# Two hybrid mixers: order of the preparation, norm gains folded, key products inside the pooled slot

**Profiler page.** The page is one execution under the profiler, slowest core; times in us unless marked ns, Lnnn a source line. Parts: engine busy times, 40 slices in busy tenths (PEclk is TensorE's granted clock), DMA queues, the critical chain, the costliest instruction groups (busy, mean ns, idle before and its releaser), DMA issues.

```text
span 1538.4 us, 21975 instructions
## 1 busy us (share of the span) xinstructions
PE 1432.1 (93%) x8233; PEld 1245.3 (81%) x8233; DVE 1093.7 (71%) x1565; ACT 837.3 (54%) x1149; POOL 58.7 (4%) x55
## 2 busy tenths in 40 slices
PE   5997899999999979899999997987999999999997
PEld 5895597999988857799999885876888888888886
DVE  3789755655567676455555777647988988988986
ACT  4444453444445833243334483423877877877875
POOL 0000000000010220000000022000000000000000
PEclk9998799999999979999999997997999999999999
DMA  8543043555554410155555451012988988988983
GB/s 293 192 163 112 27 138 109 166 190 192 192 164 135 155 55 1 58 175 181 190 192 169 131 176 61 1 42 91 407 315 333 357 306 319 375 309 311 383 306 141
DMA packets 163227, 292.95 MB, mean 190 GB/s; under 512 B 6840, under 2 KB 79316, under 8 KB 163028
## 3 DMA queue, kind: packets, MB, share of 16 engines
q1 hardware_dynamic: 162624, 291.28, 54.1%
q10 hardware_dynamic: 532, 0.67, 0.1%
HBM read 290.88 MB, written 1.05 MB: 190 GB/s over the span
## 4 chain that ended last, share of the span: by engine, by line
PE 82%; DVE 13%; ACT 2%; issue 1%; DMA 1%; POOL 1%; SPq 0%; DVEq 0%; ACTq 0%
PE bank L521 23%; PE bank L522 22%; PE bank L523 22%; DVE weights_split L1835 4%; PE bank L1148 2%; DVE arena L2011 2%; PE bank L951 2%; PE bank L960 1%; PE bank L966 1%; PE bank L1221 1%; PE bank L653 1%; PE bank L633 1%; PE bank L983 1%; PE bank L981 1%; DMA weights<-in_w_in_dram 1%
## 5 line engine op out<-in xcount | busy, mean ns | idle before, releaser
L1835 DVE TENSOR_TENSOR weights_split<-weights,weights_split 128x1024 fp32r<-128x1024 f32 (+4 forms) x266 | 305.0, 1188 | 198.4 <-ACT weights_split L1368 198.2
L1368 ACT ACTIVATE weights_split<-weights 128x1024 fp32r<-128x1024 f32 (+4 forms) x266 | 258.7, 1022 | 314.1 <-PE bank L523 312.1
L521 PE MATMUL bank<-features_split,weights_split 128*128 128x256 f32 x912 | 262.4, 288 | 15.0 <-DVE weights_split L1835 8.2
L523 PE MATMUL bank<-features_split,weights_split 128*128 128x256 f32 x912 | 260.3, 285 | 0.0
L522 PE MATMUL bank<-features_split,weights_split 128*128 128x256 f32 x912 | 260.2, 285 | 0.0
L521 PE MATMUL bank<-weights_split,features_split 128*128 128x512 f32 (+3 forms) x560 | 219.2, 391 | 15.7 <-DVE features_split L1842 7.8
L522 PE MATMUL bank<-weights_split,features_split 128*128 128x512 f32 (+3 forms) x560 | 215.0, 384 | 0.0
L523 PE MATMUL bank<-weights_split,features_split 128*128 128x512 f32 (+3 forms) x560 | 214.5, 383 | 0.0
L521 PEld LDWEIGHTS bank<-features_split,weights_split 128*128 128x128 f32 x912 | 177.3, 194 | 18.1 <-DVE weights_split L1835 9.6
L522 PEld LDWEIGHTS bank<-features_split,weights_split 128*128 128x128 f32 x912 | 177.3, 194 | 0.5
L523 PEld LDWEIGHTS bank<-features_split,weights_split 128*128 128x128 f32 x912 | 177.1, 194 | 0.0
(11 more groups left out here) (345 smaller groups left out, 2354.0 us busy)
## 6 DMA issues: line engine op xcount, KB each, us to landing
weights<-in_moe_gate_dram SPq DMA_DIRECT2D x26, 1024.0 KB, 7.0
weights<-in_moe_up_dram SPq DMA_DIRECT2D x24, 1024.0 KB, 6.7
weights<-in_moe_down_dram SPq DMA_DIRECT2D x24, 1024.0 KB, 7.7
weights<-in_w_in_dram SPq DMA_DIRECT2D x20, 1024.0 KB, 5.0
weights<-in_w_up_dram SPq DMA_DIRECT2D x16, 1024.0 KB, 5.2
weights<-in_w_down_dram SPq DMA_DIRECT2D x16, 1024.0 KB, 4.9
weights<-in_w_out_dram SPq DMA_DIRECT2D x12, 1024.0 KB, 4.8
weights<-in_ffn_gate_dram SPq DMA_DIRECT2D x11, 1024.0 KB, 5.0
```

The source lines that it names most:

```text
L521: pe.matmul(ps, lhs(0), rhs(0), start=start, stop=False, skip_group_check=shared)
L523: return pe.matmul(ps, lhs(1), rhs(0), start=False, stop=stop, skip_group_check=shared)
L1368: do(act.activation(split_flat(j)[:, 0, part], raw_flat(j)[:, part], ACT.Copy), "hi", j, b)
L1835: do(dve.tensor_tensor(split_flat(j)[:, 1, part], raw_flat(j)[:, part], split_flat(j)[:, 0, part].bitcast(F32), ALU.subtract), "lo", j)
```

**Starting point.**

| | before |
|---|---|
| time, median of 3 (range) | 1540.77 us (1539.49 to 1541.49) |
| profiled execution: its own time / its span | 1540.47 us / 1538.4 us |
| PE busy | 1432.1 us (93%) |
| DVE busy | 1093.7 us (71%) |
| ACT busy | 837.3 us (54%) |
| mean granted TensorE clock | 0.957 |

**Reference program.**

```python
def hybrid_mixer(h, w_in, ...):
    proj = h @ w_in
    (dn_q, dn_k, dn_v, dn_z, dn_a, dn_b, fx_q, fx_k, fx_v, fx_f, pl_x) = split(proj)
    o_dn = gated_deltanet(dn_q, dn_k, dn_v, dn_z, dn_a, dn_b, ...)
    o_fx = forgetting_attention(fx_q, fx_k, fx_v, fx_f, ...)
    o_pl = pool_mixer(pl_x, ...)
    return concatenate([o_dn, o_fx, o_pl], -1) @ w_out

# gated_deltanet, 6 heads of 64
q, k, v = split(silu(causal_conv(concatenate([q, k, v], -1), conv_w)), 3)
q = l2norm(heads(q)) * 64 ** -0.5
k = l2norm(heads(k))
beta = sigmoid(b)
g = -exp(a_log) * softplus(a + dt_bias)
# per chunk: decay = exp(G_i - G_j); a_mat = strict((k * beta) @ k.T * decay); solve (a_mat + I)
o = rmsnorm_2(o, onorm_g) * silu(heads(z))

# forgetting_attention, 6 heads of 64
q = rmsnorm_2(heads(q), qnorm_g)
k = rmsnorm_2(heads(k), knorm_g)
c = cumsum(log_sigmoid(f + f_bias))
s = (q @ k.T) * 64 ** -0.5 + c_i - c_j
```

**Patch.** The order of `low` against the convolution's taps is changed on VectorE. Gains of the forgetting attention's norms and of the mixer output's norm become columns: the product of the two attention gains scales the copy of the queries out of the bank, and the output gain is applied in the split. Sigmoid of beta is made of an exponential, an addition and a reciprocal. The keys are turned before the value slots instead of after them, four of six banks of key products stand in the middle of the pooled slot, and the splits of the first two wout2 slots stand behind the sixth pass of the heads. The diff is cut to its core; left out are the loading of the gains as rows, their table places and wait counts.

```diff
 def features_out(stage, actT, *name, place=0, midway=lambda: None):
     for c in range(0, shape_of(j)[1], P):
+        if c:
+            midway()
 ...
 # TensorE
     key_query_turned()
+    key_turned()
     tokens_out("fv", HT, HW + 6, 0, (l,), decay_rows)
-    key_turned()
-    features_out("pool", HT, "pool", l)
-    pe.wait_ge(*after("read", "kT", l, 2))
-    for b in range(6):
+    def key_products(b):
+        pe.wait_ge(*after("read", "kT", l, 2))
         ps = open_side("aq", l, b)
 ...
+    def some_products():
+        for b in range(4):
+            key_products(b)
+    features_out("pool", HT, "pool", l, midway=some_products)
+    for b in (4, 5):
+        key_products(b)
 ...
 # ScalarE
     if row == 0:
         do(act.activation(SM[:, 7, 0:6], wide("dn_a_log_2", l, NH), ACT.Exp))
+        do(act.activation(SM[:, 2, 0:12], SM[:, 2, 0:12], ACT.Exp), "beta_exp", l)
 ...
-    if l == 0:
-        for t in range(TT):
-            do(act.activation(X[:, t, :], XN[:, t, :], ACT.Copy, scale=ns(4, "rs")[:, t:t + 1]), "x_final", t)
     high(1)
     conv_silu(0)
     conv_silu(1)
     high(1)
     conv_silu(2)
+    final_rows(0)
 ...
     conv_silu(4)
+    final_rows(1)
 ...
-    do(act.activation(SM[:, 2, 0:12]..., ZAB[:, :, HW + 6:], ACT.Sigmoid), "beta", l)
     softlog(0)
 ...
     do(act.activation(FXSQ[:, :, :], FQ[:, :, :], ACT.Square), "fx_sq", l)
-    for p in range(3):
-        copy_out(KQ[:, p]..., psum("kqT", l, p)[:, :], "kqT", l, p)
     act.wait_ge(*after("read", "cum", l))
     do(act.activation(SM[:, 9, 0:12], SM[:, 8, 0:12], ACT.Exp))
     do(act.activation(SM[:, 10, 0:6], SM[:, 11, 0:6], ACT.Exp), "expg", l)
+    for p in range(3):
+        copy_out(KQ[:, p]..., psum("kqT", l, p)[:, :], "kqT", l, p)
+    for p in range(3):
+        copy_out(KT[:, p]..., psum("kT", l, p)[:, 0:S], "kT", l, p)
     high(1)
 ...
     do(act.activation(DD[:, :, :], DD[:, :, :], ACT.Exp, scale=-1.0), "decay", l)
-    for p in range(3):
-        copy_out(KT[:, p]..., psum("kT", l, p)[:, 0:S], "kT", l, p)
     projected("fv", FV, HW + 6)
-    high(1)
 ...
     softlog(1)
-    high(1)
-    for b in range(3):
-        copy_out(FT[:, 2 * b:2 * b + 2, :], two(psum("fT", l, b)), "fT", l, b)
+    scores_scale = col("fx_qnorm_2", l)
+    copy_out(FT[:, 0:2, :], two(psum("fT", l, 0)), "fT", l, 0, scale=scores_scale)
+    act.wait_ge(*after("filled", "fT", l, 1))
+    do(act.activation(FT[:, 2, :], psum("fT", l, 1)[:, 0:S], ACT.Copy, scale=scores_scale))
+    do(act.activation(FT[:, 3, :], psum("fT", l, 1)[:, S:], ACT.Copy), "read", "fT", l, 1)
+    copy_out(FT[:, 4:6, :], two(psum("fT", l, 2)), "fT", l, 2)
 ...
     def between_heads(s):
 ...
+        if s + EARLY == LEVELS:
+            high(2)
 ...
 # VectorE
     def gate_in(row):
         if row == 0:
-            dve.wait_ge(*after("beta", l))
+            dve.wait_ge(*after("read", "zab", l, 0, 1))
+            do(dve.tensor_scalar(six(SM[:, 2, 0:12]), ZAB[:, :, HW + 6:], -1.0, None, ALU.mult))
 ...
+    low(1)
     dve.wait_ge(*after("read", "rsb", i0))
     conv_in(0)
+    conv_chunk(0)
     low(1)
-    conv_chunk(0)
     conv_chunk(1)
     conv_in(1)
+    conv_chunk(2)
     low(1)
-    conv_chunk(2)
     conv_in(2)
+    conv_chunk(3)
     low(1)
-    conv_chunk(3)
     conv_in(3)
-    low(1)
     conv_chunk(4)
     low(1)
 ...
     head_squares("dn", SQ, 12, 1.0, 24)
+    gate_in(0)
     conv_chunk(7)
     low(1)
     conv_chunk(8)
-    gate_in(0)
     low(1)
+    head_scale("dn", QT3[:, :, 0:2 * HW], HD ** -0.5, 12, 24)
 ...
-    head_scale("dn", QT3[:, :, 0:2 * HW], HD ** -0.5, 12, 24)
+    dve.wait_ge(*after("beta_exp", l))
+    do(dve.tensor_scalar(SM[:, 2, 0:12], SM[:, 2, 0:12], 1.0, None, ALU.add))
+    own()
+    do(dve.reciprocal(SM[:, 2, 0:12], SM[:, 2, 0:12]))
 ...
     gate_out(0)
     low(1)
-    dve.wait_ge(*after("read", "dnT", l, 4))
-    do(dve.tensor_tensor(heads3(BV), heads3(QT3[:, :, 2 * HW:]), bb, ALU.mult), "bv", l)
     dve.wait_ge(*after("filled", "cum", l))
 ...
+    dve.wait_ge(*after("read", "dnT", l, 4))
+    do(dve.tensor_tensor(heads3(BV), heads3(QT3[:, :, 2 * HW:]), bb, ALU.mult), "bv", l)
 ...
     do(dve.tensor_tensor(DD[:, :, :], DD[:, :, :], upper..., ALU.mult))
-    low(1)
-    gate_in(1)
-    dve.wait_ge(*after("filled", "pool", l))
-    do(dve.tensor_tensor(XP[:, :, 16:], psum("pool", l)..., RSBM..., ALU.mult), "read", "pool", l)
     head_scale("fx", FQ, 1.0, 12)
-    own()
-    for i, name in enumerate(("fx_qnorm_2", "fx_knorm_2")):
-        for t in range(TT):
-            v = FQ[:, t, i * HW:(i + 1) * HW].rearrange("p (h c) -> p h c", c=HD)
-            do(dve.tensor_tensor(v, v, wide(name, l, HD)..., ALU.mult), "fx_normed", l)
-    for b in range(6):
+    cdve.also("fx_normed", l)
+    def key_products(b):
         dve.wait_ge(*after("filled", "aq", l, b))
         do(dve.tensor_tensor(AQ[:, 2 * b:2 * b + 2], psum("aq", l, b)..., DD..., ALU.mult), "read", "aq", l, b)
-    low(1)
+    for b in range(4):
+        key_products(b)
+    gate_in(1)
+    for b in (4, 5):
+        key_products(b)
+    dve.wait_ge(*after("filled", "pool", l))
+    do(dve.tensor_tensor(XP[:, :, 16:], psum("pool", l)..., RSBM..., ALU.mult), "read", "pool", l)
     gate_out(1)
 ...
     def between_heads(s):
 ...
+        if s + EARLY == LEVELS:
+            low(2)
 ...
     head_scale("o", O, 1.0, NH)
     own()
-    for t in range(TT):
-        v = h6(O[:, t, :])
-        do(dve.tensor_tensor(v, v, wide("dn_onorm_2", l, HD)..., ALU.mult))
-    own()
     do(dve.tensor_tensor(O[:, :, :], O[:, :, :], ZAB[:, :, 0:HW], ALU.mult), "dn_out", l)
     for b, n in ((0, 2), (1, 1)):
-        split(lambda z: CAT[:, z, 2 * b:2 * b + n, :], psum("dnoT", l, b)..., "read", "dnoT", l, b)
+        ps = psum("dnoT", l, b)...
+        dst = CAT[:, :, 2 * b:2 * b + n, :]
+        do(dve.tensor_scalar(dst[:, 0], ps, col("dn_onorm_2", l), None, ALU.mult))
+        own()
+        do(dve.scalar_tensor_tensor(dst[:, 1], ps, col("dn_onorm_2", l), dst[:, 0].bitcast(F32),
+                                    ALU.mult, ALU.subtract), "read", "dnoT", l, b)
```

More of the change, by code:

```diff
@@ L95 @@
     [("conv_w", 124)],
-    [("conv_b", 4), ("conv_ln_g", 4), ("conv_ln_b", 4), ("pool_scale_2", 4), ("dn_conv_2", 72)],
+    [("conv_b", 4), ("conv_ln_g", 4), ("conv_ln_b", 4), ("pool_scale_2", 4), ("dn_conv_2", 72),
+     ("fx_qnorm_2", LAYERS), ("fx_knorm_2", LAYERS), ("dn_onorm_2", LAYERS)],
 ]
@@ L108 @@
 _at = 0
-for _name, _n in (("norm_final_g", D), ("fx_qnorm_2", LAYERS * HD), ("fx_knorm_2", LAYERS * HD),
-                  ("dn_onorm_2", LAYERS * HD), ("dn_a_log_2", LAYERS * NH), ("dn_dt_bias_2", LAYERS * NH),
+for _name, _n in (("norm_final_g", D), ("dn_a_log_2", LAYERS * NH), ("dn_dt_bias_2", LAYERS * NH),
                   ("fx_f_bias_2", LAYERS * NH)):
@@ L551, in tokens_out, with features_out @@
                     cpe.also("slot", j)
-                def features_out(stage, actT, *name, place=0):
+                def features_out(stage, actT, *name, place=0, midway=lambda: None):
                     j, w = weights(stage)
@@ L659, in pair_outs @@
                     return outs
-                pe.wait_ge(rows_in, 16 * 13)
+                pe.wait_ge(rows_in, 16 * 19)
                 pe.wait_ge(ident_in, 16)
@@ L665, in _ @@
                 at = 0
-                for i, n in enumerate((72, 124, 88)):
+                for i, n in enumerate((72, 124, 94)):
                     mm = pe.transpose(ps[:, at:at + n], GR[0:n, i, :], ident[0:n, 0:n])
@@ L1335, in _ @@
                         src = A[name]
+                        if src.shape[-1] == HD:
+                            for z in range(2):
+                                act.dma_start(GR[at:at + n, i, z * HD:(z + 1) * HD], src).then_inc(rows_in, 16)
+                            at += n
+                            continue
                         if len(src.shape) == 1:
@@ L1548, in softlog, with final_rows @@
                            "softlog", l, row)
+                    def final_rows(t):
+                        if l == 0:
+                            do(act.activation(X[:, t, :], XN[:, t, :], ACT.Copy, scale=ns(4, "rs")[:, t:t + 1]),
+                               "x_final", t)
                     high(1)
                     copy_out(RSBM[:, :], psum("rsb", i0)[:, 0:S], "rsb", i0)
-                    if l == 0:
-                        for t in range(TT):
-                            do(act.activation(X[:, t, :], XN[:, t, :], ACT.Copy, scale=ns(4, "rs")[:, t:t + 1]),
-                               "x_final", t)
                     high(1)
@@ L1580, in _ @@
                     do(act.activation(ZAB[:, :, 0:HW], ZAB[:, :, 0:HW], ACT.Silu), "silu_z", l)
-                    do(act.activation(SM[:, 2, 0:12].rearrange("p (t h) -> p t h", t=2), ZAB[:, :, HW + 6:],
-                                      ACT.Sigmoid), "beta", l)
                     softlog(0)
@@ L1590, in _ @@
```

(45 more changed lines are left out.)

**Predicted.** TensorE was taken to mostly set the pace, waiting for VectorE. Gains of about 14.5 us a layer, less 3 and 3.5 us, left 8 us a layer, 16 us for two: 1525 us, range 1512 to 1537 us.

**Outcome.** Run time stayed within half a per cent, down by 0.27%.

The changed kernel took 1535.89 us (median of 20 runs, 1531.25 to 1539.92) against 1540.72 us of the kernel before (20 runs): a ratio of 0.9973, with a 95% interval of 0.9964 to 0.9982. That is 4.8 us faster where 16 us were forecast, and the range of 1512 to 1537 us holds it only at its slow edge. The execution that was profiled has a span of 1533.8 us and a mean granted clock of 0.959, against 0.957 before.

The account below looks back on a forecast made before the run.

Parts of the forecast that it names:

- TensorE waits for low parts of weights, and leading with them and starting the gates early saves about 5.5 us a layer: Mixer preparation: leading with the low part removes TensorE's 3.5 us wait for VectorE; early gates save perhaps 2 us more.
- The keys, turned earlier, now wait for ScalarE's copies behind a table load, 3 us: Before the value slots: TensorE waits until ScalarE, after a 1.28 us table load, copies the key and query blocks; 3 us lost.
- The two splits placed in the heads cost 3.5 us: In the heads: two splits, about 2.5 us each, precede the last head's probabilities on VectorE, which TensorE awaits; 3.5 us lost.
- The forecast's own worst case: Value-slot stall 6 us, head splits 5 us, pooled slot gains only 7 us: 4 us lost per layer, 1549 us; slower 0.07.
- The first inverse matmul comes 8 us earlier, as gain multiplies and a split leave VectorE's chain: After the pooled slot: 4.9 us of multiplies, 2.5 us of split and part of a 6.0 us wait go, partly overlapping; 8 us.
- Dropping the output gain gives 1 us: At the mixer output: TensorE's 2.2 us wait for VectorE shrinks by an estimated 1 us.

**Why the forecast of 16 us missed: the splits in the heads cost 8 us a layer.**

The change made the kernel 4.8 us faster, 1535.89 against 1540.72 us, where 16 us were forecast. The main cause is where the two splits of the first two slots of the output projection (wout2) were put. On VectorE they stand straight ahead of the last head's probabilities, and TensorE has nothing else to do until these come: it waited 4.74 us there instead of 0.33, and its granted clock from the first chunk's values to the state products was 0.66 instead of 1.00. That stretch grew from 6.73 to 14.97 us, by 8.24 us, in the first mixer and by 8.10 in the second. With those splits made one pass of the heads later on VectorE, behind the probabilities, and nothing else changed, it fell back to 6.74 us, and the kernel took 1521.83 us beside 1538.41 us of the kernel before: 16.6 us faster (a ratio of 0.9893) where the change as it stands is 4.8 us faster (0.9973).

Point by point:

- *TensorE waits for low parts of weights, and leading with them and starting the gates early saves about 5.5 us a layer.* The size came out, in part by luck. From the row scales to the gate sums the first mixer took 45.00 us instead of 50.54, 5.54 us less. TensorE's waits gave 3.9 us of it (6.08 to 2.14): the wait of 3.47 us before the third convolution slot was to go and left 1.29 us, for the reading of a bank. The other 1.6 us is less busy time for the same matmuls, at a granted clock of 1.00 instead of 0.97, which was not forecast.
- *The keys, turned earlier, now wait for ScalarE's copies behind a table load, 3 us.* The mechanism and the wait itself were right (3.1 us, with 1.28 us of table load ahead of the copies), the term was too small: from the gate sums to the decay rows it took 12.90 us instead of 7.33, 5.57 us more. The stretch also took in the keys' own transposes, which stood behind the decay rows before, and its granted clock was 0.87 instead of 1.00. With the keys turned and copied out where they were before the change it was 7.32 us, and the kernel took 1529.33 us, 9.1 us less than the kernel before.
- *The two splits placed in the heads cost 3.5 us.* This is the step that failed. The place was seen, but only part of the 5 us of splits was priced as a wait, and nothing for the clock; it cost 8.24 us, 4.41 us as wait and 3.8 us as work at the lower clock. The forecast's own worst case had 5 us here.
- *The first inverse matmul comes 8 us earlier, as gain multiplies and a split leave VectorE's chain.* From the decay rows to that matmul it took 27.33 us instead of 32.94, 5.61 us less (7.15 in the second mixer, where the pooled slot ran at a granted clock of 1.00 instead of 0.90). GpSimd takes 2.0 us of what was won: the pooled bank is now read after the key products, so GpSimd's window sums run beside the first inverse level, and VectorE's operations on two SBUF operands slow down. With that reading moved behind the second level, the time from the last key products to the first inverse matmul fell from 10.49 to 8.46 us in both mixers.
- *Dropping the output gain gives 1 us.* Right: 1.06 us, and TensorE's wait there fell from 2.2 to 1.2 us.
- Not forecast: from the first inverse matmul to the first chunk's values it took 50.38 us instead of 53.06, 2.7 us less with the same matmuls, at a granted clock of 0.90 instead of 0.85.

Priced as measured, the two costs are 13.8 us for a layer instead of 6.5, and the forecast 8 us a layer become 0.7 (14.5 - 13.8); the traces show 0.84 and 2.69 us. That the winnings of the first mixer came to 14.9 us, near the 14.5 forecast, is luck: the 2.7 us that were not forecast made up for the 2.4 us that the first inverse matmul fell short. Both losses were in what the change added, not in what it removed: with the keys turned behind the value slots again and the splits behind the probabilities, and all the rest of the change kept, the kernel took 1508.24 us, a ratio of 0.9809 (0.9778 to 0.9840) to the kernel before.

The clock's part is read from the same twelve matmuls, the first chunk's outputs: they took 2.82 us after the wait of 4.74 us, and 1.55 us in the kernel before, where TensorE waited 0.33 us. All six such waits of 4.7 us, in the two mixers of the three kernels that kept the splits there, stand in a stretch with a granted clock of 0.65 or 0.66. The wait of 3.1 us at the turned keys is less regular: of eight in four kernels, five stand in a stretch at 0.87 and three in one at 1.00. In the pooled slot's stretch behind it the clock was 1.00 in some mixers and 0.90 or less in others, with and without such a wait, and why is not shown. The Trainium skill, "TensorE: Matmul & The Clock Gate", Part 1, says that "the default state is throttled, and activity releases the throttle"; the traces agree with it behind the waits of 4.7 us, and behind those of 3.1 us in five cases of eight.

**What to carry to other kernels.**

Work moved off one engine's chain has to go where the other engine isn't about to wait: the same 4.6 us of splits cost 8 us ahead of the probabilities, and one pass later they left that stretch at the 6.7 us of the kernel before. Price a new stall of TensorE with the work behind it, not by the wait alone; here 4.4 us more of waiting cost another 3.8 us at the lower clock, and with a wait of 3.1 us the stretch grew by 4.3 to 5.8 us, the moved transposes included. When transposes go through a ring of four banks, check who frees the bank four places back before moving one forward.

**What the runs showed of the hardware.**

GpSimd's adds slowed VectorE's operations on two SBUF operands. In the changed kernel two subtractions of the first inverse level took 2.87 us beside GpSimd's window sums, and 1.75 us when those sums were made to start later. It goes the other way too: one of GpSimd's adds of 64 x 256 took 1.44 us beside VectorE's first inverse level, and the same add 0.73 us when started later. With the two wout2 splits back in the preparation the same is seen on a split: VectorE's timeline of that kernel, and GpSimd's three adds beside the second of its lines (start us, us, instruction):

```profile
532.23 2.36 DVE L1855 TENSOR_TENSOR weights_split<-weights,weights_split 128x1024 fp32r<-128x1024 f32 x2 [0.42 <-ACT weights_split L1382]
...
542.11 4.00 DVE L1855 TENSOR_TENSOR weights_split<-weights,weights_split 128x1024 fp32r<-128x1024 f32 x2 [0.54 <-ACT weights_split L1382]
```

```profile
542.01 5.00 POOL L1808 TENSOR_TENSOR mixer_side<-mixer_side 128x512 f32<-128x512 f32 x3
```

The same split of 128 x 2048 takes 2.36 us alone and 4.00 us beside the adds. The four gain multiplies that the change took out, 4.90 us in the kernel before, ran while GpSimd was adding too; an estimate from the output gain's multiplies of the same shape (1.03 us for two in the kernel before) is 2.1 us for four without that. The Trainium skill, "SBUF — State Buffer", section "Who interferes with whom", says that a VectorE instruction with two SBUF inputs contends with a GpSimd instruction that reads SBUF; the traces agree, with 1.75 against 2.87 us for the two subtractions.
